# Gated-convolution tiles worked in their PSUM banks, with divisions in later slots, in a hybrid attention and convolution layer on eight cores

## The chip, the cores and the metric

The kernel runs as one program on the 8 cores of one Trainium2 chip. Each core has TensorE (PE, matrix products), VectorE (DVE), ScalarE (ACT), GpSimd (POOL), SyncE (SP, which here only issues DMAs), an SBUF memory and eight PSUM banks into which TensorE writes. The metric is the device time of the slowest core, in microseconds (us), as a median of runs. Before the change it is 621.29 us over 3 runs (619.47, 621.29 and 624.96).

## What is computed

One decoder layer over 2048 tokens of 1024 channels, in float32. The part that matters here (`cols` stands for the column ranges of one projection):

```python
h = rmsnorm(x, g_mix)
z = h @ w_in                      # gb, gc, xc (512 each), q, k, v, f_logit
y_conv = gb * causal_dwconv(gc * xc, w_conv)          # three taps
log_f  = log_sigmoid(f_logit + b_f)
y_attn = softmax(q k^T / 8 + F[t] - F[s], causal) v   # F = cumsum(log_f), 8 heads of 64
mix = concat(rmsnorm(y_conv) * g1, rmsnorm(y_attn) * g2)
x = x + mix @ w_o
u = causal_dwconv(rmsnorm(x) @ w_up, w_ffn_conv)
x = x + (silu(g) * a) @ w_down                        # a, g = halves of u
out = rmsnorm(x)
```

The norm's factor 1/rms of a token (`rstd`) is not applied to `x` but to the results: with raw products c, x and b of a token, `gb`, `gc` and `xc` are b, c and x each times `rstd`.

## The kernel before

**Work and cores.** Each core owns 256 tokens, and works on 260 with the halo of two convolutions (`W`; 258 are `Q`). Keys and values of all tokens are computed on every core. To reach float32 accuracy each operand is split into a high part (rounded, by ScalarE or VectorE) and a low part (the rest), and a product is three matmuls (`split_product`). A weight slab of 128x1024 is loaded by SyncE into one of six raw places, `Slabs.high` (ScalarE, L194) makes its high part, `Slabs.low` (GpSimd, L201) the low part. A slab needs one of four places (`PLACES`), which the product of the slab four before it releases.

**Phases.** The program has three blocks, with a barrier between them that all engines must reach: `project` (keys, values, queries and the first five convolution tiles), `attend`, and `mix_and_feed` (output projection and the feed-forward part). Within a block each engine runs its own list in the order in which the code issues it, with semaphores between the engines. On the profiled core the first barrier opens at 223.7 us and the second one at 372.9 us.

**Convolution tiles.** There are 12 products of 128x260 (`n` = 0 to 11), in four channel groups `i = n // 3` of three parts: c, x and b. The first five (`EARLY_CONV`) are made in `project`, in a ring of six PSUM banks; the other seven in `attend`, two of them ahead of everything (`CONV_ALONE`), the rest in pieces of 9 matmuls beside the first scores, in the banks of `CONV_BANKS`. `Conv.scale` (L228) multiplies each by `rstd` from PSUM into an SBUF tile (`c_gate`, `x_in`, `b_gate`). `Conv.convolve` then has five steps in SBUF: `prod = c_gate * x_in` (L238), three taps that add up in `conv_mixed` (L246 once, L248 twice), and `y = b_gate * conv_mixed` (L252). A bank is free once its tile is scaled.

**Attention.** A head has 8 groups of two key tiles; a slot is one group. `first_score` (L1068) computes unshifted scores 12 slots ahead into one pair of banks; `maximum` (VectorE, L1254 and L1256) takes them into `run_max`, and the next `first_score` waits for it. So VectorE has to come by once in every slot. At the end of a head `turn_max`, `make_shift` (L1269, L1273, L1275: the negated maximum and its high and low parts), `turn_shift` (L1109) and `place_shift` bring the maximum into rows that `score` (L1087, L1088) adds. Then come the exponential and the high part (ScalarE), the low part (`p_lo`: GpSimd L1035 in groups 0, 2, 4, 5 and 6 of a head, VectorE L1287 in the others) and `sum_values` four slots later. For pairs of heads `divide` (L1296, L1298) gives `y = num / den` in three parts, in the slots of `DIVIDE_SLOTS` of heads 3, 5 and 7. GpSimd has a slab's low part to make behind the slots 7, 15 and 23.

**Queue of SyncE in `attend`.** The keys, queries and values of heads 0 to 2, six slabs of the output weights, and from head 3 on `load_keys`, which waits until an earlier head is scored. The rows of `q_c` and `q_b` that come from the gates may be loaded only once constant rows are set (`ones_set`, GpSimd L1004 to L1009).

Of the kernel before, what the change touches and what calls it, by code (L numbers as in the profile page):

```python
# [18 lines left out]
F32 = mybir.dt.float32  # L19
# [7 lines left out]
P = 128  # L27
# [36 lines left out]
class Memory:  # L64


    def __init__(self, nc, ctx):
        self.nc, self.ctx = nc, ctx
# [33 lines left out]
EARLY_CONV = 5  # L102
SLAB = C * VC // 2

AHEAD = FIRST_CONV + EARLY_CONV + PLACES - 2
# [98 lines left out]
class Conv:  # L204


    def __init__(self, nc, m, k):
        self.nc, self.k = nc, k
        self.c_gate = m.sb("c_gate", [P, 2, W])
        self.x_in = m.sb("x_in", [P, 2, W])  # L210
        self.b_gate = m.sb("b_gate", [P, 2, Q])
        self.prod = m.sb("prod", [P, W])
        self.mixed = m.sb("conv_mixed", [P, Q])
        self.w = m.sb("w_conv", [P, TAPS, KT])
        self.rstd = m.sb("rstd_own", [P, W])
        self.scaled = m.sem("conv_scaled")
        self.step = m.sem("conv_step")

    STEPS = 2 + TAPS
# [10 lines left out]
    def convolve(self, dve, i, steps=range(STEPS)):  # L230
        v, done = self.nc.vector, self.STEPS * i
        for step in steps:
            back = step - 1
            if step == 0:
                dve.wait_ge(self.scaled, 3 * i + 3)
                if i >= 1:
                    dve.wait_ge(self.step, done)
                v.tensor_tensor(self.prod[:, :], self.c_gate[:, i % 2, :], self.x_in[:, i % 2, :],  # L238
                                ALU.mult).then_inc(self.step, 1)
            elif back < TAPS:  # L240

                weight = self.w[:, TAPS - 1 - back, i:i + 1]
                seen = self.prod[:, HALO - back:HALO - back + Q]
                dve.wait_ge(self.step, done + step)
                if back == 0:
                    v.tensor_scalar(self.mixed[:, :], seen, weight, None, ALU.mult).then_inc(self.step, 1)  # L246
                else:
                    v.scalar_tensor_tensor(self.mixed[:, :], seen, weight, self.mixed[:, :], ALU.mult,  # L248
                                           ALU.add).then_inc(self.step, 1)
            else:  # L250
                dve.wait_ge(self.step, done + step)
                v.tensor_tensor(self.k["y"][:, i, :], self.b_gate[:, i % 2, :], self.mixed[:, :],  # L252
                                ALU.mult).then_inc(self.step, 1)
# [13 lines left out]
def project(nc, k, a, d, psum, slabs, conv):  # L267

    with ExitStack() as ctx:
# [79 lines left out]
        def ring_bank(n):  # L349
            return psum[:, n % RING, :]  # L350
# [311 lines left out]
        def _(dve):  # L662
# [95 lines left out]
            for n, key in enumerate(OUTS):  # L758
# [9 lines left out]
                if key[0] == "v":  # L768
                    split_value(key)
                elif key[0] == "conv":  # L770
                    dve.wait_ge(projected, n + 1)
                    conv.scale(dve, key[1], ring_bank(n))
                    if key[1] % 3 == 2 and key[1] + 1 < EARLY_CONV:
                        conv.convolve(dve, key[1] // 3)
                else:
                    scale_key(key)
# [21 lines left out]
def attend(nc, k, a, d, psum, slabs, conv):  # L798
# [27 lines left out]
    DIVIDE_SLOTS = (0, 2, 4)  # L826
# [13 lines left out]
    CONV_BANKS = (2, 3, 4, 5, 2, 4, 6)  # L840
# [17 lines left out]
    with ExitStack() as ctx:  # L858
# [13 lines left out]
        neg_max = m.sb("neg_max", [P, SPREAD])  # L872
# [48 lines left out]
        shift_ps = psum[:, 7, 0:Q]  # L921
        mix_sum_ps = psum[:, 7, 0:Q]
# [4 lines left out]

        def conv_ps(n):
            return psum[:, CONV_BANKS[n], 0:W]
# [63 lines left out]
        def _(pool):  # L993
# [10 lines left out]
            g.memset(q_b[SHIFT:ROWS, :, :].bitcast(F32), 1.0)  # L1004
            g.memset(q_c[SHIFT:ROWS, :, :].bitcast(F32), 1.0).then_inc(ones_set, 1)
            pool.wait_ge(ones_set, 1)
            g.memset(q_c[SHIFT:F_ROW, :, :].bitcast(F32), 0.0).then_inc(ones_set, 1)
            pool.wait_ge(ones_set, 2)
            g.memset(shift[:, :, :].bitcast(F32), 0.0).then_inc(shift_zeroed, 1)  # L1009
# [29 lines left out]
        def _(pe):  # L1039
            def conv_piece(n, c):  # L1040
                if c == 0:
                    pe.wait_ge(slabs.split, KV_SLABS + first + n + 1)
                    if CONV_BANKS[n] in CONV_BANKS[:n]:
                        pe.wait_ge(conv.scaled, EARLY_CONV + CONV_BANKS.index(CONV_BANKS[n]) + 1)
                (hi, lo), (x_hi, x_lo) = slabs.place(first + n), slabs.own_x()
                end = split_product(nc, conv_ps(n), [(hi[:, c, :], lo[:, c, :], x_hi[:, c, :], x_lo[:, c, :])], c == 0,
                                    c == C - 1)
                if c == C - 1:
                    end.then_inc(slabs.conv_projected, 1)
# [24 lines left out]
            def score(n):  # L1074
# [4 lines left out]
                if n >= 2:  # L1079
                    pe.wait_ge(exp_done, n - 1)  # L1080
                else:
                    pe.wait_ge(conv.scaled, EARLY_CONV + max(i + 1 for i, b in enumerate(CONV_BANKS) if
                                                             b // PAIR == n + 1))
# [29 lines left out]
            def sum_values(n):  # L1113
                h, g = at(n)
                s = h % 2
                if g == 0:
                    pe.wait_ge(v_loaded[s], DMA * (h // 2 + 1))
                    if h == 0:
                        pe.wait_ge(values_set, 1)
                        pe.wait_ge(conv.scaled, CONV_SLABS)  # L1120
                    else:
                        pe.wait_ge(sum_taken, h)
# [105 lines left out]
        def _(dve):  # L1228
            v = nc.vector

            taps = []

            def convolve_some(steps):
                for _ in range(min(len(taps), steps)):
                    i, step = taps.pop(0)
                    conv.convolve(dve, i, [step])

            def mix_conv(n):
                if (EARLY_CONV + n) % 3 == 0:
                    convolve_some(len([i for i, _ in taps if i <= (EARLY_CONV + n) // 3 - 2]))  # L1240
                dve.wait_ge(slabs.conv_projected, n + 1)
                conv.scale(dve, EARLY_CONV + n, conv_ps(n))
                if (EARLY_CONV + n) % 3 == 2:
                    taps.extend(((EARLY_CONV + n) // 3, step) for step in range(conv.STEPS))
# [55 lines left out]

            for n in range(CONV_ALONE):
                mix_conv(n)
            scaled = CONV_ALONE
# [451 lines left out]
def build(nc, a, out):  # L1755
    with ExitStack() as ctx:
# [20 lines left out]
        conv = Conv(nc, m, k)  # L1777
# [73 lines left out]
```

## Time and profile before

| | us |
|---|---|
| median of 3 runs | 621.29 |
| the profiled execution's own time | 618.25 |
| its span on the slowest core (core 4) | 616.5 |
| spans of the other cores | 611.4 to 616.3 |
| TensorE busy | 577.2 (94%) |
| VectorE, ScalarE, GpSimd busy | 427.9, 306.2, 281.7 |

The profile comes from one execution. A span runs from the first to the last instruction of a core. An engine's busy time counts its instructions and not its waits, and a matmul row's length includes its flow through the array, so that matmuls in a row start 0.12 us apart and last 0.28 us. A bracket behind a row of a timeline says how long the engine sat idle before it and what released it; PEq L269 is the barrier between two phases. The granted clock is that of TensorE as a share of 2.4 GHz: 0.50 is its level of 1.2 GHz. In rows of single lines the three numbers are the shortest, median and longest duration in nanoseconds.

### The profile page before, as it was taken

To read this page: it belongs to the slowest core of one execution; us is meant where nothing else is said; L and a number is where in the kernel's file an instruction comes from. 1 tells how busy PE (TensorE), PEld (TensorE's weight loads), DVE (VectorE), ACT (ScalarE), POOL (GpSimd) and SP (SyncE) were. 2 spreads that over 40 slices of the span, in tenths; PEclk is the share of its full clock that TensorE was granted. 3 is DMA by queue.
4 is the path that set the end of the run, shared out by engine and by line. 5 is a ranking of instruction groups with operands and counts; after the bars stand their busy time and mean duration, and the time that the engine had idled before them with its cause. 6 is when DMAs were issued, how large, how long until landed. Compare 5 with 4: busy or idle time off the path is not lost. (4 is left out here: it accounts for less than half of the span.)

```text
span 616.5 us, 10975 instructions; the slowest of 8 cores (611.4 to 616.5 us)
## 1 busy us (share of the span) xinstructions
PE 577.2 (94%) x4244; PEld 546.2 (89%) x4244; DVE 427.9 (69%) x589; ACT 306.2 (50%) x501; POOL 281.7 (46%) x170
## 2 busy tenths in 40 slices
PE   6999999999999988999798999979999999999975
PEld 5899799899988987898798999968999999999974
DVE  2556766466545358777888876767878888887874
ACT  5726143143154422379576795644555454545443
POOL 3940020020036985157544563744655665566512
PEclk9999999999999988999899999979999999999996
DMA  8575441541836889978669934602554455445311
GB/s 235 181 205 174 168 172 69 183 158 69 270 138 177 248 191 220 288 172 210 164 138 233 258 69 142 224 18 107 203 199 158 157 205 193 151 171 205 137 35 69
DMA packets 50444, 104.23 MB, mean 169 GB/s; under 512 B 5404, under 2 KB 25532, under 8 KB 50236
## 3 DMA queue, kind: packets, MB, share of 16 engines
q1 hardware_dynamic: 50248, 103.52, 55.8%
q8 instruction: 34, 0.56, 0.4%
q14 instruction: 18, 0.15, 0.1%
q10 hardware_dynamic: 144, 0.00, 0.0%
HBM read 84.32 MB, written 19.19 MB: 168 GB/s over the span
## 5 line engine op out<-in xcount | busy, mean ns | idle before, releaser
L201 POOL TENSOR_TENSOR w_lo<-w_raw,w_hi 128x1024 fp32r<-128x1024 f32 (+1 forms) x72 | 179.3, 2509 | 147.7 <-ACT w_hi L194 137.1
L84 PE MATMUL psum<-h_hi,w_hi 128*128 128x258 f32 x352 | 103.0, 293 | 1.8 <-POOL w_lo L201 1.3
L85 PE MATMUL psum<-h_lo,w_hi 128*128 128x258 f32 x352 | 100.5, 286 | 0.0
L86 PE MATMUL psum<-h_hi,w_lo 128*128 128x258 f32 x352 | 100.0, 284 | 0.0
L194 ACT ACTIVATE w_hi<-w_raw 128x1024 fp32r<-128x1024 f32 (+1 forms) x72 | 72.9, 1048 | 19.1 <-PE psum L86 12.1
L1035 POOL TENSOR_TENSOR p_lo<-p_sb,p_hi 128x516 fp32r<-128x516 f32 x37 | 49.2, 1335 | 57.5 <-ACT p_hi L1176 57.2
L84 PE MATMUL psum<-w_hi,x_hi 128*128 128x260 f32 x256 | 73.1, 286 | 0.0
L86 PE MATMUL psum<-w_hi,x_lo 128*128 128x260 f32 x256 | 72.3, 283 | 0.0
L84 PEld LDWEIGHTS psum<-h_hi,w_hi 128*128 128x128 f32 x352 | 67.3, 191 | 5.4 <-POOL w_lo L201 4.2
L85 PE MATMUL psum<-w_lo,x_hi 128*128 128x260 f32 x256 | 72.1, 281 | 0.0
L86 PEld LDWEIGHTS psum<-h_hi,w_lo 128*128 128x128 f32 x352 | 67.7, 192 | 0.0
L85 PEld LDWEIGHTS psum<-h_lo,w_hi 128*128 128x128 f32 x352 | 67.5, 192 | 0.1
L481 POOL TENSOR_TENSOR k_lo<-k_f,k_hi 128x512 fp32r<-128x512 f32 (+1 forms) x20 | 25.3, 1265 | 86.7 <-ACT k_hi L596 86.7
L1170 ACT ACTIVATE p_sb<-psum 128x516 f32<-128x516 f32 x64 | 38.3, 598 | 35.8 <-PE psum L1088 32.4
L84 PE MATMUL psum<-x_hi,wk_hi 128*128 128x512 f32 x128 | 51.1, 400 | 3.0 <-DVE x_lo L667 3.0
L1562 PE MATMUL psum<-ff_hi,dn_hi 128*128 128x256 f32 x176 | 49.5, 281 | 4.5 <-DVE dn_lo L1738 4.5
L1256 DVE TENSOR_TENSOR run_max<-run_max,psum 128x516 f32<-128x516 f32 x56 | 38.6, 689 | 18.4 <-PE psum L1068 12.0
L86 PE MATMUL psum<-x_hi,wk_lo 128*128 128x512 f32 x128 | 49.9, 390 | 0.0
L85 PE MATMUL psum<-x_lo,wk_hi 128*128 128x512 f32 x128 | 49.9, 390 | 0.0
L1564 PE MATMUL psum<-ff_lo,dn_hi 128*128 128x256 f32 x176 | 49.3, 280 | 0.0
L1566 PE MATMUL psum<-ff_hi,dn_lo 128*128 128x256 f32 x176 | 49.3, 280 | 0.0
L1732 DVE TENSOR_TENSOR ff<-u_sb,s_sb 128x256 f32<-128x256 f32 x22 | 34.3, 1557 | 20.8 <-ACT s_sb L1645 20.8
(194 smaller groups left out, 1627.1 us busy)
## 6 DMA issues: line engine op xcount, KB each, us to landing
w_raw<-in_w_up SPq DMA_DIRECT2D x44, 512.0 KB, 5.1
dn_raw<-in_w_down SPq DMA_DIRECT2D x22, 512.0 KB, 3.7
v_d<-v_st SPq DMA_DIRECT2D x16, 512.0 KB, 2.8
w_raw<-in_w_own SPq DMA_DIRECT2D x16, 512.0 KB, 7.2
v_h<-v_d SPq DMA_DIRECT2D x8, 1024.0 KB, 8.8
x_raw<-in_x_chunks SPq DMA_DIRECT2D x15, 512.0 KB, 6.1
k_hi_d<-k_hi SPq DMA_DIRECT2D x16, 256.0 KB, 2.1
k_lo_d<-k_lo SPq DMA_DIRECT2D x16, 256.0 KB, 2.7
```

The lines of the kernel that those rows point to most:

```text
L84: nc.tensor.matmul(out, l_hi, r_hi, start=start and n == 0, stop=False)
L85: nc.tensor.matmul(out, l_hi, r_lo, start=False, stop=False)
L86: last = nc.tensor.matmul(out, l_lo, r_hi, start=False, stop=stop and n == len(parts) - 1)
L194: self.nc.scalar.activation(hi, raw, ACT.Copy).then_inc(self.hi_ready, 1)
L201: self.nc.gpsimd.tensor_tensor(lo, raw, hi.bitcast(F32), ALU.subtract).then_inc(self.split, 1)
L1035: g.tensor_tensor(p_lo[:, n % SPLIT_RING, :, :], p_sb[:, n % P_RING, :, :], p_hi[:, n % SPLIT_RING, :, :].bitcast(F32), ALU.subtract).then ...
L1170: nc.scalar.activation(p_sb[:, n % P_RING, :, :], score_ps(n), ACT.Exp).then_inc(exp_done, 1)
L1256: v.tensor_tensor(run_max[:, :, :], run_max[:, :, :], first_ps, ALU.max).then_inc(maxed, 1)
L1562: nc.tensor.matmul(to, dn_hi[:, f % 2, cols], ff_hi[:, f % 2, :], start=f == 0 and c % 2 == 0, stop=False, skip_group_check=True)
L1564: nc.tensor.matmul(to, dn_hi[:, f % 2, cols], ff_lo[:, f % 2, :], start=False, stop=False, skip_group_check=True)
L1566: end = nc.tensor.matmul(to, dn_lo[:, f % 2, cols], ff_hi[:, f % 2, :], start=False, stop=last, skip_group_check=True)
L1732: v.tensor_tensor(ff[:, f % 2, :], u_sb[:, 2 * f % 4, :], s_sb[:, f % 2, :], ALU.mult) \
```

## The change

**In the PSUM banks.** `Conv.scale` multiplies c by `rstd_sq`, the squared factor, into the SBUF tile `c_gate`, now one buffer; x is multiplied by that tile in place in its PSUM bank and is then the whole product `prod`; b is multiplied by `rstd` in place. The taps read the bank, and `y` reads b's bank. `x_in`, `b_gate` and `prod` go, and with them one of five steps of each group, four instructions in all. `rstd_sq` is one new instruction in `project`. A bank of x is now held until the third tap and one of b until `y`; `CONV_BANKS` and TensorE's waits follow (`released`).

**Order on VectorE.** The taps of a group follow its x tile, not its b tile, and the taps of group 1 stand at the head of `attend`.

**Shift.** `neg_max` lies in PSUM bank 7, beside the turned maxima.

**Divisions.** `DIVIDE_SLOTS` goes from (0, 2, 4) to (2, 3, 4).

**Constant rows.** VectorE sets them, where GpSimd did.

**Slabs.** `AHEAD` falls from 11 to 10: the high and low parts of own slab 10, the second one that TensorE needs in `attend`, are made there and not in `project`.

```diff
+CONV_BANKS = (3, 4, 5, 3, 2, 4, 6)
-AHEAD = FIRST_CONV + EARLY_CONV + PLACES - 2
+AHEAD = FIRST_CONV + EARLY_CONV + 1
...
-    def scale(self, dve, n, bank):
+    def scale(self, dve, n):
         i, part = n // 3, n % 3
-        if i >= 2:
-            dve.wait_ge(self.step, self.STEPS * (i - 1))
-        to = (self.c_gate, self.x_in, self.b_gate)[part]
-        lo = HALO if part == 2 else 0
-        self.nc.vector.tensor_tensor(to[:, i % 2, :], bank[:, lo:W], self.rstd[:, lo:W], ALU.mult).then_inc(self.scaled, 1)
+        v, bank = self.nc.vector, self.product(n)
+        if part == 0:
+            if i >= 1:
+                dve.wait_ge(self.scaled, 3 * i - 1)
+            v.tensor_tensor(self.c_gate[:, :], bank, self.rstd_sq[:, :], ALU.mult).then_inc(self.scaled, 1)
+        elif part == 1:
+            dve.wait_ge(self.scaled, 3 * i + 1)
+            v.tensor_tensor(bank, bank, self.c_gate[:, :], ALU.mult).then_inc(self.scaled, 1)
+        else:
+            gate = bank[:, HALO:W]
+            v.tensor_tensor(gate, gate, self.rstd[:, HALO:W], ALU.mult).then_inc(self.scaled, 1)
...
+            seen = self.product(3 * i + 1)[:, HALO - back:HALO - back + Q]
+            if back == 0:
+                v.tensor_scalar(self.mixed[:, :], seen, weight, None, ALU.mult).then_inc(self.step, 1)
             else:
+                v.scalar_tensor_tensor(self.mixed[:, :], seen, weight, self.mixed[:, :], ALU.mult,
+                                       ALU.add).then_inc(self.step, 1)
+        else:
+            v.tensor_tensor(self.k["y"][:, i, :], self.product(3 * i + 2)[:, HALO:W], self.mixed[:, :],
+                            ALU.mult).then_inc(self.step, 1)
+    def released(self, pe, n):
+        i, part = n // 3, n % 3
+        if part == 0:
+            pe.wait_ge(self.scaled, n + 1)
+        else:
+            pe.wait_ge(self.step, self.STEPS * i + (TAPS if part == 1 else TAPS + 1))
...
                 if key == ("k", last, KT - 1):
+                    gate_lows()
                     dve.wait_ge(rstd_copied, 1)
-                    gate_lows()
+                    v.tensor_tensor(conv.rstd_sq[:, :], conv.rstd[:, :], conv.rstd[:, :],
+                                    ALU.mult).then_inc(rstd_copied, 1)
...
-    DIVIDE_SLOTS = (0, 2, 4)
+    DIVIDE_SLOTS = (2, 3, 4)
...
-        neg_max = m.sb("neg_max", [P, SPREAD])
+        neg_max = psum[:, 7, SPREAD * P:SPREAD * P + SPREAD]
...
+            v.memset(q_b[SHIFT:ROWS, :, :].bitcast(F32), 1.0)
+            v.memset(q_c[SHIFT:ROWS, :, :].bitcast(F32), 1.0).then_inc(ones_set, 1)
+            dve.wait_ge(ones_set, 1)
+            v.memset(q_c[SHIFT:F_ROW, :, :].bitcast(F32), 0.0).then_inc(ones_set, 1)
+            v.memset(shift[:, :, :].bitcast(F32), 0.0).then_inc(shift_zeroed, 1)
+            convolve_some(TAPS)
             for n in range(CONV_ALONE):
                 mix_conv(n)
+                convolve_some(1)
```

VectorE at the start of `attend`, from the barrier (the two branches) to the third `run_max`, before:

```order
L269 UNCONDITIONAL_BRANCH
L1227 UNCONDITIONAL_BRANCH
L228 TENSOR_TENSOR b_gate<-psum,rstd_own 128x258
L228 TENSOR_TENSOR c_gate<-psum,rstd_own 128x260
L1254 COPY run_max<-psum 128x516
L238 TENSOR_TENSOR prod<-c_gate,x_in 128x260
L246 TENSOR_SCALAR conv_mixed<-prod,w_conv 128x258
L1256 TENSOR_TENSOR run_max<-run_max,psum 128x516
L248 SCALAR_TENSOR_TENSOR conv_mixed<-prod,w_conv,conv_mixed 128x258 x2
L1256 TENSOR_TENSOR run_max<-run_max,psum 128x516
```

and with the change:

```order
L1313 MEMSET q_b 6x774
L1314 MEMSET q_c 6x774
L1316 MEMSET q_c 2x774
L1317 MEMSET shift 128x210
L252 TENSOR_SCALAR conv_mixed<-psum,w_conv 128x258
L254 SCALAR_TENSOR_TENSOR conv_mixed<-psum,w_conv,conv_mixed 128x258 x2
L240 TENSOR_TENSOR psum<-psum,rstd_own 128x258
L257 TENSOR_TENSOR y<-psum,conv_mixed 128x258
L234 TENSOR_TENSOR c_gate<-psum,rstd_own_squared 128x260
L1266 COPY run_max<-psum 128x516
L1268 TENSOR_TENSOR run_max<-run_max,psum 128x516 x2
```

The taps and `y` of group 1 now stand ahead of the first maximum, and no convolution step stands between the first three maxima.

VectorE in slots 24 to 28, where head 3 has its divisions (`rden`, `y<-num,rden`), before:

```order
L1256 TENSOR_TENSOR run_max<-run_max,psum 128x516
L1296 RECIPROCAL rden<-den 128x86
L1298 TENSOR_TENSOR y<-num,rden 128x86
L1256 TENSOR_TENSOR run_max<-run_max,psum 128x516
L1287 TENSOR_TENSOR p_lo<-p_sb,p_hi 128x516
L1256 TENSOR_TENSOR run_max<-run_max,psum 128x516
L1296 RECIPROCAL rden<-den 128x86
L1298 TENSOR_TENSOR y<-num,rden 128x86
L1256 TENSOR_TENSOR run_max<-run_max,psum 128x516
L1261 TENSOR_TENSOR top<-run_max 128x258
L1287 TENSOR_TENSOR p_lo<-p_sb,p_hi 128x516
```

and with the change:

```order
L1268 TENSOR_TENSOR run_max<-run_max,psum 128x516 x2
L1299 TENSOR_TENSOR p_lo<-p_sb,p_hi 128x516
L1268 TENSOR_TENSOR run_max<-run_max,psum 128x516
L1308 RECIPROCAL rden<-den 128x86
L1310 TENSOR_TENSOR y<-num,rden 128x86
L1268 TENSOR_TENSOR run_max<-run_max,psum 128x516
L1273 TENSOR_TENSOR top<-run_max 128x258
L1299 TENSOR_TENSOR p_lo<-p_sb,p_hi 128x516
L1308 RECIPROCAL rden<-den 128x86
L1310 TENSOR_TENSOR y<-num,rden 128x86
```

The first division has left slot 24. The second one stands in slot 27, behind a low part of the same slot.

## Rows read from the trace of the kernel before

**Rows 1.** the page, busy time and share of the span of each engine

```profile
PE 577.2 (94%) x4244; PEld 546.2 (89%) x4244; DVE 427.9 (69%) x589; ACT 306.2 (50%) x501; POOL 281.7 (46%) x170
```

**Rows 2.** spans and granted clock of two of the eight cores

```profile
core 4: 616.5 us, clock 0.976
core 6: 615.7 us, clock 0.972
```

**Rows 3.** TensorE's waits, core 4, 200 to 400 us: total, times, longest

```profile
PE psum L1068 <- DVE run_max L1256: 7.6, 5, 3.7
PE psum L1109 <- DVE shift L1275: 2.9, 3, 1.3
PE psum L1068 <- DVE run_max L1254: 1.1, 1, 1.1
PE psum L1068 <- DMA q_b<-gate_rows: 0.9, 1, 0.9
```

**Rows 4.** windows, core 4: length, busy times, granted clock, DMA share, GB/s

```profile
224.90:228.30 3.40, 3.40 (x19) 3.40 (x18) 0.00 (x0) 0.86 (x1) 3.29 (x4) 0.51 0.81 195
238.20:241.90 3.70, 3.70 (x20) 3.70 (x20) 1.88 (x4) 2.30 (x3) 2.81 (x2) 0.55 1.13 264
303.40:310.10 6.70, 6.66 (x30) 6.37 (x31) 3.86 (x7) 1.88 (x4) 0.00 (x0) 0.50 0.41 87
244.00:264.00 20.00, 18.21 (x142) 16.81 (x141) 16.44 (x32) 5.64 (x11) 2.76 (x2) 1.00 1.05 278
```

**Rows 5.** timeline, phase boundary, core 4: start, duration, instruction, idle before

```profile
216.83 2.38 DVE L246 TENSOR_SCALAR conv_mixed<-prod,w_conv 128x258 f32<-128x258 f32 x1
219.24 3.02 DVE L248 SCALAR_TENSOR_TENSOR conv_mixed<-prod,w_conv,conv_mixed 128x258 f32<-128x258 f32 x2
222.98 0.42 DVE L228 TENSOR_TENSOR x_in<-psum,rstd_own 128x260 f32<-128x260 f32 x1
223.72 0.36 PE L84 MATMUL psum<-wk_hi,w_hi 128*128 128x260 f32 x1 [2.38 <-PEq L269]
```

**Rows 6.** timeline of the first scores, core 4, VectorE and TensorE

```profile
233.64 2.33 DVE L246 TENSOR_SCALAR conv_mixed<-prod,w_conv 128x258 f32<-128x258 f32 x1
236.62 0.51 PE L1068 MATMUL psum<-q_c,k_b 70*128 70x258 f32 x2 [2.56 <-DVE run_max L1256]
```

**Rows 7.** timeline, core 4: subtract at 270, division at 299, GpSimd beside it

```profile
269.95 2.14 DVE L1287 TENSOR_TENSOR p_lo<-p_sb,p_hi 128x516 fp32r<-128x516 f32 x1
298.60 4.19 DVE L1298 TENSOR_TENSOR y<-num,rden 128x86 f32<-128x86 f32 x1
299.11 2.35 POOL L201 TENSOR_TENSOR w_lo<-w_raw,w_hi 128x1024 fp32r<-128x1024 f32 x1
301.42 1.26 POOL L1035 TENSOR_TENSOR p_lo<-p_sb,p_hi 128x516 fp32r<-128x516 f32 x1
```

**Rows 8.** single lines, core 4: count, shortest/median/longest ns, first and last start

```profile
L709 DVE SCALAR_TENSOR_TENSOR v_st<-psum,rstd_col,v_st x32: 472/480/487, 47.6 to 173.9; 128x256 fp32r<-128x256 f32 x32
L1275 DVE TENSOR_TENSOR shift<-neg_max,shift x8: 160/161/1270, 252.0 to 357.1; 86x3 fp32r<-86x3 f32 x8
L1004 POOL MEMSET q_b<- x1: 742/742/742, 223.7 to 223.7; 6x774 f32 x1
```

**Rows 9.** core 6: wait, window, divisions; core 5: boundary, window

```profile
PE psum L1068 <- DVE run_max L1256: 5.2, 6, 2.7
298.00:315.00 17.00, 15.06 (x109) 14.19 (x109) 15.71 (x23) 11.79 (x23) 10.88 (x9) 0.90 0.80 173
L1298 DVE TENSOR_TENSOR y<-num,rden x9: 248/668/1349, 300.0 to 362.5; 128x86 f32<-128x86 f32 x9
224.70 0.36 PE L84 MATMUL psum<-wk_hi,w_hi 128*128 128x260 f32 x1 [1.42 <-PEq L269]
225.00:229.00 4.00, 4.00 (x36) 4.00 (x35) 0.43 (x1) 2.80 (x3) 3.88 (x5) 1.00 0.59 138
```

**Rows 10.** timeline of the SyncE queue, core 4: the loads of head 3 begin

```profile
266.66 0.58 SPq L954 DMA_DIRECT2D k_b<-k_hi_d  x1
```

More of the change, by code:

```diff
@@ L204, with __init__ @@
 class Conv:
[L207 to L212, printed above, removed]
+    STEPS = TAPS + 1
+    def __init__(self, nc, m, k, psum):
+        self.nc, self.k, self.psum = nc, k, psum
+        self.c_gate = m.sb("c_gate", [P, W])
         self.mixed = m.sb("conv_mixed", [P, Q])
@@ L230, in convolve @@
-    def convolve(self, dve, i, steps=range(STEPS)):
-        v, done = self.nc.vector, self.STEPS * i
[L232 to L249, printed above, removed]
-            else:
-                dve.wait_ge(self.step, done + step)
-                v.tensor_tensor(self.k["y"][:, i, :], self.b_gate[:, i % 2, :], self.mixed[:, :],
-                                ALU.mult).then_inc(self.step, 1)
@@ new lines, in convolve @@
+    def convolve(self, dve, i, back):
+        v, done = self.nc.vector, self.STEPS * i
+        dve.wait_ge(self.scaled, 3 * i + (3 if back == TAPS else 2))
+        if done + back > 0:
+            dve.wait_ge(self.step, done + back)
+        if back < TAPS:
+            weight = self.w[:, TAPS - 1 - back, i:i + 1]
+            seen = self.product(3 * i + 1)[:, HALO - back:HALO - back + Q]
+            if back == 0:
+                v.tensor_scalar(self.mixed[:, :], seen, weight, None, ALU.mult).then_inc(self.step, 1)
+            else:
+                v.scalar_tensor_tensor(self.mixed[:, :], seen, weight, self.mixed[:, :], ALU.mult,
[3 more added lines that the diff above has]
+                            ALU.mult).then_inc(self.step, 1)
@@ L258, with last_in @@
+    def released(self, pe, n):
[4 more added lines that the diff above has]
+            pe.wait_ge(self.step, self.STEPS * i + (TAPS if part == 1 else TAPS + 1))
+    def last_in(self, bank, end):
+        return max(n for n in range(end) if self.bank(n) == bank)
 OUTS = []
@@ L771, in _ @@
                     dve.wait_ge(projected, n + 1)
-                    conv.scale(dve, key[1], ring_bank(n))
-                    if key[1] % 3 == 2 and key[1] + 1 < EARLY_CONV:
-                        conv.convolve(dve, key[1] // 3)
+                    if key[1] == 0:
+                        dve.wait_ge(rstd_copied, 2)
+                    conv.scale(dve, key[1])
+                    if key[1] % 3 == 2:
+                        for back in range(conv.STEPS):
+                            conv.convolve(dve, key[1] // 3, back)
                 else:
@@ L1229, in _ @@
             v = nc.vector
-            taps = []
+            taps = [(EARLY_CONV // 3, back) for back in range(TAPS)]
             def convolve_some(steps):
                 for _ in range(min(len(taps), steps)):
-                    i, step = taps.pop(0)
-                    conv.convolve(dve, i, [step])
+                    conv.convolve(dve, *taps.pop(0))
             def mix_conv(n):
-                if (EARLY_CONV + n) % 3 == 0:
-                    convolve_some(len([i for i, _ in taps if i <= (EARLY_CONV + n) // 3 - 2]))
+                i, part = (EARLY_CONV + n) // 3, (EARLY_CONV + n) % 3
                 dve.wait_ge(slabs.conv_projected, n + 1)
-                conv.scale(dve, EARLY_CONV + n, conv_ps(n))
-                if (EARLY_CONV + n) % 3 == 2:
-                    taps.extend(((EARLY_CONV + n) // 3, step) for step in range(conv.STEPS))
+                conv.scale(dve, EARLY_CONV + n)
+                if part == 1:
+                    taps.extend((i, back) for back in range(TAPS))
+                elif part == 2:
+                    taps.append((i, TAPS))
             def maximum(n):
```

29 lines of the change are left out of this document (12 added, 17 removed).

## The prediction, as recorded before the changed kernel was timed

> **What bounds the kernel now.** I read the page's busy times first. TensorE is busy for 94% of the span [rows 1], so time can only come out of its idle stretches, and out of the stretches in which it runs at half its clock. All eight cores do the same work, and the metric is the slowest one: core 4 with 616.5 us, core 6 close behind with 615.7 [rows 2]. So each term is asked twice, for core 4 and for a core like core 6.
>
> Then TensorE's waits between 200 and 400 us, the part of the program that the change touches [rows 3]. The large ones are waits for VectorE: 7.6 us for the running maximum, 2.9 for the shift, 1.1 for the first maximum of a head. Beside them stands the barrier, 2.38 us [rows 5]. The timelines show what VectorE did meanwhile. It was not short of time; single instructions of it took many times their usual length while GpSimd was in a subtract:
> - at the barrier a tap took 2.38 us and two further ones 3.02, and VectorE's last tile ended at 223.40, 2.1 us after TensorE's last matmul (223.72 less 2.38 is 221.34) [rows 5];
> - in the first slots `prod` and a tap that took 2.33 us stood between two maxima, and TensorE stood still for 2.56 us [rows 6];
> - in slot 24 a multiply of 128x86 took 4.19 us, ending as GpSimd's last subtract of a row of them ended (301.42 plus 1.26 is 302.68), and TensorE stood still for 3.7 us [rows 3, 7];
> - the shift's third instruction takes 0.16 us as a rule and 1.27 at worst [rows 8].
>
> All of these read two SBUF tiles, or work from one SBUF tile to another. VectorE instructions that read PSUM and one SBUF tile never stretch: 32 of 0.472 to 0.487 us [rows 8], and 0.42 for a tile's scaling [rows 5]. That is the mechanism on which I stake the forecast.
>
> The windows add the second half of the price [rows 4]. After each of the three long stops the granted clock fell to 0.50, its 1.2 GHz level: for 3.4 us after the barrier, for 3.7 after the second stop, for 6.7 after the third. A stretch at 0.50 does half its work, so these cost 1.7, 1.7 and 3.35 us more. On core 5 the barrier's stop was 1.42 us long, and in the 4 us behind it the clock was 1.00 [rows 9].
>
> **The change part by part**, with core 4's numbers.
>
> *Barrier.* VectorE's steps of group 0 now read PSUM: three taps and `y` at 0.42 to 0.49 each, in place of 5.4 us of taps alone. It is done long before TensorE ends, and its last tile follows TensorE's last product: 221.34 plus 0.42 is 221.8. The barrier opened 0.3 us after VectorE's end and will again, at 222.15: 1.5 us earlier. TensorE's stop shrinks to 0.8 us, which by rows 9 brings no fall of the clock: 1.7 more.
>
> *Slab 10.* Its high part (about 1 us) and low part (2.35 to 2.4, as [rows 7]) now follow the barrier, so TensorE can begin its second tile 3.7 us after it, and is ready at 2.9. Cost 0.75. Were its first tile slower, the cost would be less: 0 to 0.75.
>
> *Constant rows.* Three memsets took 0.74 us each on GpSimd [rows 8], and SyncE reached the load that waits for them 2.8 us after the barrier. VectorE's price is not in the trace; between GpSimd's 0.74 and three times its 0.42 for 260 elements, three of them take 2.2 to 3.8 us, and the loads start 0 to 1.0 later. I take 0, as TensorE's two tiles before the first score last until 6.6. The three taps that come next, 1.4 us, delay no maximum.
>
> *First slots.* No convolution step stands between the first maxima, and none contends any more. The 2.56 us go, and the 1.7 at low clock. The small stop of 1.1 at a head's first maximum came behind a stretched tap and goes too. In all 5.35. What VectorE writes into PSUM has no row here; I take 0.42 as for writes to SBUF; twice that on each of 20 such steps would still lie beside matmuls.
>
> The Trainium skill has a rule against this edit, on the page "VectorE: DVE Perf Modes", section "Why PSUM operands drop a tier": an operand in PSUM rules out the mode in which a one-source float32 operation runs twice as fast. By that page the first tap of each group is slower from PSUM. No wait hangs on it.
>
> *Third stop.* Slot 24's division leaves the place behind the slab's subtract. Core 4 gains 3.7 plus 3.35, 7.05 in all. What is next in line there is VectorE's own low part in slot 25, which will meet the same subtract. After slab 7 this was 2.14 us [rows 7]. Against it too: in slots 25 to 29 of heads 3 and 5 VectorE has now something extra in every slot, and slot 27 holds a maximum, a low part and a division, more than in any slot before. I take 1.0 for both, between nothing and half of the block of 2.14 in each of the two heads. Core 6 has no such long stop: its longest wait is 2.7 us and the other five sum to 2.5 [rows 9], where core 4's other three sum to 7.6 - 3.7 - 2.6 = 1.3. The 1.2 between them is what it lost here at most, and its clock was 0.90 over 17 us, which is 1.7. So core 6 gains 2.9 less 1.0.
>
> Here the page "SBUF — State Buffer" of the Trainium skill, section "Who interferes with whom", says that the later of the two engines blocks until the first one's instruction has finished. The 4.19 us row disagrees: it spans the ends of two GpSimd instructions. By the page a division would lose 2.35 us at most, by the row a whole run of subtracts. The row decides, and a rival is made from it below.
>
> *Shift.* `neg_max` in PSUM leaves one SBUF tile to each instruction. Of 2.9 us of waits [rows 3] I take 2.4.
>
> *Squared factor.* One instruction of two SBUF reads in `project`, perhaps behind a running subtract: 0.4 to 2.8 us of VectorE, while TensorE has a ring of six banks ahead of it. Nothing.
>
> *Loads.* What is gained must not run into the DMA queues. From 244 to 264 us they are full, share 1.05 [rows 4], with the output weights in them; head 3's keys are issued at 266.66 into empty queues [rows 10]. With attention some 7 us earlier they are issued at 259 to 260, and the queues drain at 264 less 1.5. So 0 to 3 us of waiting, and key loads of later heads, one of which was late by 0.9 before [rows 3], lose slack. I take 1.5.
>
> **Sum.** Core 4: 1.5 + 1.7 - 0.75 + 5.35 + 7.05 - 1.0 + 2.4 - 1.5 = 14.75, to 601.7. Core 6: the same with 2.9 in place of 7.05 is 10.6, to 605.1. The slowest core then is one like core 6, and 616.5 less 605.1 is 11.4. The profiled execution took 618.25 (its span and 1.75 around it) and would take 607; the median of the runs is 3.0 higher, so 621.3 less 11.4 gives **610 us**.
>
> **The rivals.**
>
> 1. *The loads take the place of VectorE.* The queues drain as above, head 3's keys come 3 us late instead of in time, and the later five heads wait 0.9 each as one did [rows 3], with one stop long enough for a fall of the clock, 1.7. That is 9.2 less the 1.5 already in the sum: 617.7. For it speaks the share of 1.05, against it that only one of seven heads waited on core 4. Chance 0.10.
>
> 2. *It does not do what it says.* VectorE contends all the same, as its taps still read `conv_mixed` and a pointer to a weight in SBUF. Then the barrier stays and with it 3.2 us, half of the 5.35 comes back and the shift's 2.4: 610.0 + 3.2 + 2.7 + 2.4 = 618.3. Against it stand 32 rows of just that form (PSUM, pointer, SBUF tile) that never stretched [rows 8], though GpSimd was seldom busy beside them. Chance 0.07.
>
> 3. *Slower: whole runs of subtracts block three times.* Divisions in slots 26, 27 and 28 fall among GpSimd's subtracts, which sit in groups 0, 2, 4, 5 and 6, and the low part in slot 25 falls behind the slab. Each block like that of 4.19 us costs 3.7 on TensorE and 3.35 at low clock. Two of them give 610 + 14.1 - 1.0 = 623, no change; from the third one on it is slower: 630. For it speaks that VectorE got no turn between subtracts in slot 24; against it, that on core 6 none of nine divisions took over 1.35 us, and 0.67 in the median [rows 9]. Chance 0.04.
>
> 4. *More is gained.* The slowest core gains as core 4 does: 601.7 + 1.75 + 3.0 = 606.5. If besides no load is late and nothing is lost by the crowded slots, 2.5 less: 604. Chance 0.09.
>
> **How the numbers follow.** The forecast, 606 to 614, has 0.70. The range runs from 604 to 617: it takes in rival 4 and most of the distance to rivals 1 and 2, as a mixture of a late load and the forecast is likelier than either bound. One measurement of this kernel tells about 1% from no change, 6.2 us, so faster is below 615.1. Faster: 0.70 + 0.09, and 0.04 from mild forms of rivals 1 and 2, is 0.83. Slower 0.04, the rest 0.13.
>
> **What would show it.** Right: `psum<-psum,c_gate` and the taps at 0.4 to 0.5 us each, whatever GpSimd does; TensorE's stop at the barrier under 1.2 us and a clock of 1.00 behind it; no wait over 1 us for the maximum in the first 12 slots; the shift's instructions at 0.16; attention ending some 9 us or more sooner on every core. Wrong: stretched rows with a PSUM operand; waits for DMA of several us in front of first scores of heads 2 to 4; a clock at 0.50 behind stops of 1 us; divisions of over 2 us in slots 26 to 28. The whole falls if the slowest core's time is set by something behind attention, where cores differ by 2 us already.

## The result: no gain, and what the profile after shows

The changed kernel took 623.77 us in the median of 20 runs (619.49 to 649.80), the kernel before 621.39 beside it (20 runs). The ratio is 1.0045, with a 95% interval of 1.0025 to 1.0065; it leaves out executions in a slower state, such as one of 650 us in which cores 0 to 3 have a mean clock of .82 to .86, and the counts below leave out those with a core under .90. The forecast was 610, with a range of 604 to 617. By the bound of 1% this is no change; if anything it is a little slower. The profiled execution took 623.04 us, 4.8 more than that of before.

The cores' spans and mean clocks of that execution, to be laid beside [rows 2]:

```profile
core 1: 614.4 us, clock 0.979
...
core 4: 620.5 us, clock 0.934
core 5: 621.3 us, clock 0.927
core 6: 614.8 us, clock 0.980
```

Two things differ. Four cores (2 to 5) ran at a mean clock of .93, spans 620.3 to 621.3. The other four are not faster either: 614.4 to 619.2, where the eight cores of before took 611.4 to 616.5.

TensorE's waits between 200 and 400 us, first core 4 and then core 6 (waited for: total us, times, longest), as [rows 3, 9] for before:

```profile
PE psum L1080 <- DVE run_max L1268: 5.9, 7, 2.6
PE psum L1080 <- DMA q_b<-gate_rows: 4.8, 3, 2.5
PE psum L84 <- PEq L286: 0.8, 1, 0.8
PE psum L1099 <- DMA k_a<-k_lo_d: 0.6, 1, 0.6
```

```profile
PE psum L1080 <- DMA q_b<-gate_rows: 5.4, 2, 5.1
PE psum L1080 <- DVE run_max L1268: 4.6, 7, 1.4
PE psum L1099 <- DMA k_a<-k_lo_d: 2.0, 1, 2.0
```

The shift has left the list (2.9 us before), the barrier's stop shrank from 2.4 to 0.8, the maximum waits fell from 8.7 (7.6 and 1.1 for a head's first) to 6.2 (5.9 and 0.3). In their place stand key loads: 5.4 and 7.4 us in sum, against 0.9 before on core 4.

The long stops of core 4 from the barrier to 340 us, from TensorE's timeline (start, us, ..., in brackets the idle time before and what ended it):

```profile
225.59 0.36 PE L84 MATMUL psum<-wk_hi,w_hi 128*128 128x260 f32 x1 [0.80 <-PEq L286]
233.83 0.50 PE L1080 MATMUL psum<-q_c,k_b 70*128 70x258 f32 x2 [1.49 <-DMA q_b<-gate_rows]
252.88 0.38 PE L1080 MATMUL psum<-q_c,k_b 70*128 70x258 f32 x1 [1.09 <-DVE run_max L1268]
275.64 0.80 PE L1080 MATMUL psum<-q_c,k_b 70*128 70x258 f32 x2 [2.53 <-DMA q_b<-gate_rows]
306.73 0.39 PE L1080 MATMUL psum<-q_c,k_b 70*128 70x258 f32 x1 [2.61 <-DVE run_max L1268]
336.00 0.50 PE L1080 MATMUL psum<-q_c,k_b 70*128 70x258 f32 x2 [0.80 <-DMA q_b<-gate_rows]
```

The 2.56 us of [rows 6] have no successor. The third stop [rows 3, 7] is still there, with 2.61 us, and head 3's keys come 2.53 late.

VectorE's rows around the barrier (core 4) show that the new instructions cost what was assumed: 0.44 for a product written into PSUM, 0.37 for a first tap and 0.48 for each of the next two (1.08 for both with the gap between them), though GpSimd was in subtracts from 226.75 to 236.19, and 0.70 for a memset:

```profile
224.82 0.44 DVE L237 TENSOR_TENSOR psum<-psum,c_gate 128x260 f32<-128x260 f32 x1 [2.45 <-PE psum L86]
225.77 0.70 DVE L1313 MEMSET q_b<- 6x774 f32 x1 [0.51 <-PEq L286]
228.47 0.37 DVE L252 TENSOR_SCALAR conv_mixed<-psum,w_conv 128x258 f32<-128x258 f32 x1
228.94 1.08 DVE L254 SCALAR_TENSOR_TENSOR conv_mixed<-psum,w_conv,conv_mixed 128x258 f32<-128x258 f32 x2
```

The third stop has a new owner. First VectorE, then GpSimd, on core 4 of the changed kernel (the maximum that TensorE waits for starts at 306.00, behind the low part):

```profile
302.01 4.06 DVE L1299 TENSOR_TENSOR p_lo<-p_sb,p_hi 128x516 fp32r<-128x516 f32 x1
```

```profile
298.08 3.86 POOL L1047 TENSOR_TENSOR p_lo<-p_sb,p_hi 128x516 fp32r<-128x516 f32 x3 [1.89 <-ACT p_hi L1188]
301.90 2.39 POOL L202 TENSOR_TENSOR w_lo<-w_raw,w_hi 128x1024 fp32r<-128x1024 f32 x1
304.25 1.27 POOL L1047 TENSOR_TENSOR p_lo<-p_sb,p_hi 128x516 fp32r<-128x516 f32 x1
```

VectorE's own low part started 0.1 us after the slab's subtract and ended at 306.07, 0.55 after GpSimd's second one (304.25 plus 1.27 is 305.52). So it stood for both of them, as the division did in [rows 7].

Last the feed stage, 420 to 575 us, on core 1 and on core 4 of the changed kernel (length, busy times of TensorE, its loads, VectorE, ScalarE and GpSimd, granted clock, DMA share, GB/s):

```profile
420.00:575.00 155.00, 153.97 (x1257) 150.77 (x1256) 125.46 (x157) 79.31 (x124) 91.08 (x36) 1.00 0.49 183
```

```profile
420.00:575.00 155.00, 154.77 (x1162) 154.56 (x1162) 122.31 (x154) 76.68 (x120) 86.46 (x34) 0.81 0.48 174
```

In the same time core 4 does 1162 matmuls where core 1 does 1257. Cores 2 to 5 are like core 4. From the second barrier to the end they take 249.4 to 251.3 us, the other four 243.5 to 245.2.

### Where the time went, from barrier to barrier

I measured each core from the first barrier's opening to the second's ("attention"), and summed in it TensorE's waits of 0.2 us or more by what ended them. The entries are means over the eight cores of one profiled execution, in us. The stop at the barrier ends with its opening, so it lies in the column of the first barrier and not in attention. The last two columns are the time of the first barrier and the time from the second one to the end. The rows below the second belong to the experiments.

| kernel | attention | barrier | DMA | maximum | shift | first barrier | second barrier to end |
|---|---|---|---|---|---|---|---|
| before | 144.8 | 2.3 | 0.8 | 7.0 | 2.4 | 224.4 | 244.9 |
| changed | 145.9 | 0.9 | 6.2 | 5.8 | 0 | 225.5 | 247.3 |
| before again (first experiment) | 144.0 | 1.9 | 1.0 | 6.9 | 2.1 | 223.4 | 246.4 |
| before with the new division slots | 145.8 | 2.1 | 0.7 | 8.2 | 3.1 | 224.4 | 247.8 |
| changed, tiles moved back | 144.7 | 0.8 | 5.3 | 6.0 | 0 | 222.7 | 245.0 |
| changed, loads in another order | 143.8 | 1.1 | 5.6 | 5.2 | 0 | 225.5 | 247.3 |

The change removed 5 us of waits for VectorE and the barrier (1.4, 1.2 and 2.4), and waits for loads grew by 5.4. Around attention the kernel lost 1.0 us ahead of it and 2.4 us behind it. Differences of under 1 us between two rows say little: the two profiles of the kernel before differ by 0.8 in attention and 1.5 behind it.

The half clock did not go either. Between the barriers TensorE's clock is 0.50 for 8.9 us of a core before (7.6 in the second profile of that kernel) and for 10.2 in the changed kernel, on average. Half of the part of it in which TensorE worked is what it costs: 4.2 us before (3.5), 4.2 changed. What left the barrier and the first slots stands at head 3's first scores now: on seven of eight cores TensorE waited 2.5 to 5.2 us for head 3's keys at about 276 us (the expectations below name four cores), and on all seven the clock fell to 0.50 for 6.8 us around the end of that wait. On core 4 (length, busy times, granted clock, DMA share, GB/s):

```profile
274.90:281.70 6.80, 6.06 (x28) 6.02 (x29) 2.01 (x3) 3.40 (x8) 2.37 (x3) 0.50 1.06 235
```

### Why 512-column matmuls are slower ahead of attention

TensorE's work in `project` ended at 223.5 to 225.7 us on the eight cores, 2.4 later on average than before, though the diff changes nothing that TensorE does there. Grouped by shape, core 0, 60 to 220 us, the changed kernel:

```profile
L84 PE MATMUL psum<-x_hi,wk_hi 128*128 128x512 f32 x94 | 37.7, 401 | 0.0
L86 PE MATMUL psum<-x_hi,wk_lo 128*128 128x512 f32 x95 | 37.5, 395 | 0.0
L85 PE MATMUL psum<-x_lo,wk_hi 128*128 128x512 f32 x94 | 37.2, 395 | 0.0
```

In the kernel before these three means are 399, 389 and 390 ns. Where such matmuls follow each other without a gap they start 0.227 us apart before and 0.231 to 0.234 after, 0.2325 in the mean, on every core and with the granted clock at 1.00 in both. The projection has 384 of them; at 5.5 ns more each they make 2.1 of the 2.4 us. The 260-column ones did not change (285 and 283 ns in both).

### The profile page after: what moved, and what is told of

The parts are those of the page before. It is cut to its first block and busy times, and to the rows that moved or that the text cites. A ratio compares the mean times of both kernels' runs of the same rounds, so it can differ in the third digit from the quotient of the medians.

```text
span 621.3 us, 10988 instructions; the slowest of 8 cores (614.4 to 621.3 us)
## 1 busy us (share of the span) xinstructions
PE 592.0 (95%) x4244; PEld 562.7 (91%) x4244; DVE 414.8 (67%) x590; ACT 307.5 (49%) x501; POOL 278.0 (45%) x166
## 5 line engine op out<-in xcount | busy, mean ns | idle before, releaser
L84 PE MATMUL psum<-h_hi,w_hi 128*128 128x258 f32 x352 | 106.4, 302 | 1.2 <-POOL w_lo L202 0.8
L85 PE MATMUL psum<-h_lo,w_hi 128*128 128x258 f32 x352 | 105.5, 300 | 0.0
L86 PE MATMUL psum<-h_hi,w_lo 128*128 128x258 f32 x352 | 105.4, 300 | 0.0
L84 PEld LDWEIGHTS psum<-h_hi,w_hi 128*128 128x128 f32 x352 | 75.0, 213 | 1.9 <-POOL w_lo L202 1.2
L85 PEld LDWEIGHTS psum<-h_lo,w_hi 128*128 128x128 f32 x352 | 75.1, 213 | 0.1
L86 PEld LDWEIGHTS psum<-h_hi,w_lo 128*128 128x128 f32 x352 | 74.9, 213 | 0.0
L1581 PE MATMUL psum<-ff_hi,dn_hi 128*128 128x256 f32 x176 | 52.5, 298 | 0.3 <-DVE dn_lo L1757 0.3
L1583 PE MATMUL psum<-ff_lo,dn_hi 128*128 128x256 f32 x176 | 52.4, 298 | 0.0
L1585 PE MATMUL psum<-ff_hi,dn_lo 128*128 128x256 f32 x176 | 52.4, 298 | 0.0
L1659 ACT ACTIVATE u_sb<-z_sb,w_ffn_conv 128x256 f32<-128x256 f32 x44 | 20.9, 506 | 62.1 <-DVE z_sb L1737 62.1
```

The source lines that it names most:

```text
L84: nc.tensor.matmul(out, l_hi, r_hi, start=start and n == 0, stop=False)
L85: nc.tensor.matmul(out, l_hi, r_lo, start=False, stop=False)
L86: last = nc.tensor.matmul(out, l_lo, r_hi, start=False, stop=stop and n == len(parts) - 1)
L1581: nc.tensor.matmul(to, dn_hi[:, f % 2, cols], ff_hi[:, f % 2, :], start=f == 0 and c % 2 == 0, stop=False, skip_group_check=True)
L1583: nc.tensor.matmul(to, dn_hi[:, f % 2, cols], ff_lo[:, f % 2, :], start=False, stop=False, skip_group_check=True)
L1585: end = nc.tensor.matmul(to, dn_lo[:, f % 2, cols], ff_hi[:, f % 2, :], start=False, stop=last, skip_group_check=True)
```

## The experiments

Theories after the comparison: (A) the change moved the tiles in SBUF, and their places slow the 512-column matmuls and bring the low clock of the feed stage; (B) these two belong to the chip and the moment; (1) inside attention the key loads took the place of VectorE; (2) the new division slots did not remove the third stop but gave it to the low part of slot 25. The four kernels ran on one chip, three rounds each.

### The kernel before, as a control

No edit.

> The kernel before, unchanged, as a control: its execution is profiled beside the variants on one chip, and the span and mean clock of each of its cores are listed for every run. In the profile of the changed kernel cores 2 to 5 ran the feed stage at a granted clock of 0.81 over 420 to 575 us (mean clock .93, spans to 621), and the 512-column matmuls of the projection started 0.2335 us apart, where the kernel before shows 0.2273 and no core under .97. Theory A (both belong to the changed kernel: its denser TensorE stream or its SBUF layout brings them): every core of this control stays at .965 to .98 in nearly all runs, with 0.2273 us between matmuls. Theory B (both belong to the chip and the moment, not to the kernel): cores at .93 appear here as often as in the changed kernel, in half of the runs or more, and the spacing is 0.2335.

Measured: ratio 0.9994 (0.9961 to 1.0027). The profiled execution has a lowered pair, in the kernel before. Its spans and clocks:

```profile
core 4: 617.6 us, clock 0.933
core 5: 618.4 us, clock 0.932
core 6: 610.0 us, clock 0.981
```

Cores 4 and 5 take 251.3 and 251.2 us behind the second barrier, where the rest take 243.0 to 245.2. So the low clock does not belong to the changed kernel alone. In every run on record it takes two neighbouring cores (0 and 1, 2 and 3, 4 and 5, 6 and 7) together. The runs list each core's mean clock, so I counted pairs below .945:

```
kernel                          pairs lowered    mean span, pair free / lowered
before (both groups of runs)     27 of 160        613.9 / 620.2
changed                          32 of 76         614.7 / 620.8
changed, tiles moved back         3 of 36         612.2 / 620.5
before, new division slots       13 of 40         616.5 / 622.1
changed, loads reordered         13 of 40         614.2 / 619.8
```

A lowered pair ends about 6 us later. The kernel before is met by it in 23 of 40 runs, the changed one in 18 of 19. In the 17 runs of before without one the mean time is 620.4 us, in those with one 623.4. The spacing of the 512-column matmuls was 0.227 us on all cores, the first profile's level. So B holds for the existence of the low clock, and the spacing belongs to the changed kernel, as A says; for how often the low clock comes neither is decided.

### The changed kernel with its tiles moved back

```
+        self.pad = m.sb("pad_conv", [P, 1296])
...
+        pad = m.sb("pad_max", [P, SPREAD])
```

> The changed kernel with one unused tile of 5184 bytes per partition where the convolution's tiles stood before and one of 12 bytes in place of neg_max, so that every later tile lies in SBUF where it lies in the kernel before. Theory A1 (the layout slows the projection's matmuls and brings the clock of 0.81 in the feed stage): the projection ends 2.4 us earlier on each core than in the changed kernel (223 rather than 225.5), no core has a mean clock near .93, the slowest span is 613 to 616, ratio to the kernel before .985 to .993. Theory A2 (the denser stream of the change brings the low clock, whatever the layout): the same as the changed kernel, ratio 1.000 to 1.007, cores at .93 remain. Theory B (chip and moment): the same ratio to the kernel before as the changed kernel would show here, cores at .93 in both kernels.

Measured: 620.46 us, ratio 0.9965 (0.9937 to 0.9993). The same rows as above, core 0, 60 to 220 us:

```profile
L84 PE MATMUL psum<-x_hi,wk_hi 128*128 128x512 f32 x93 | 37.1, 399 | 0.0
L86 PE MATMUL psum<-x_hi,wk_lo 128*128 128x512 f32 x94 | 36.6, 389 | 0.0
L85 PE MATMUL psum<-x_lo,wk_hi 128*128 128x512 f32 x94 | 36.6, 389 | 0.0
```

The means are back at 399 and 389, and the first barrier opens at 222.7 us on average, 2.8 earlier than in the other variant of the changed kernel that ran beside it (225.5). Two unused tiles are the whole difference to the changed kernel, and the order of loads in which that other variant differs begins only behind the barrier. The spacing is back at 0.227 us on all eight cores, and 0.232 in the other variant. So the place of tiles in SBUF is shown to be the cause of this part: 2.8 us on average, of which 2.1 are the spacing itself. Which tiles, and why a place matters, was not tried.

None of its cores was lowered in the profiled execution, and 3 of 36 pairs in all. This is what A1 expects, and the slowest span is 615.6, but the ratio misses its .985 to .993, and the kernel before with new division slots has the places of before too, and there 13 of 40 were lowered. The places of tiles alone do not explain the counts.

Attention stays at 144.7. On core 6, its slowest one, the waits are those of the changed kernel:

```profile
PE psum L1082 <- DMA q_b<-gate_rows: 8.1, 3, 4.8
PE psum L1082 <- DVE run_max L1270: 5.8, 7, 2.6
```

The window of the same core from the barrier to 352 us shows the DMA engines at .94:

```profile
222.00:352.00 130.00, 115.60 (x895) 110.90 (x894) 92.85 (x160) 79.53 (x142) 68.03 (x48) 0.95 0.94 210
```

### The kernel before with the new division slots alone

```
-    DIVIDE_SLOTS = (0, 2, 4)
+    DIVIDE_SLOTS = (2, 3, 4)
```

> The kernel before with one part of the change alone: divisions in slots 2, 3 and 4 of a head rather than 0, 2 and 4. The prediction's term for this part (third stop) was 7.05 less 1.0 us on a core like core 4 and 2.9 less 1.0 on one like core 6, so 2 to 6 us less: ratio .990 to .997. Rival (VectorE's low part in slot 25 meets the same subtract of GpSimd and stands as long, as the changed kernel shows with 4.05 us for it and a stop of TensorE of 2.6 us on cores 0, 1, 4 and 5): a stop of about 2.6 us stays near 302 us with half clock behind it, and the ratio is .998 to 1.003.

Measured: 623.84 us, ratio 1.0029 (0.9995 to 1.0063). The rival is right, and the stop is not only kept but longer on most cores. VectorE and GpSimd on core 4:

```profile
298.38 4.06 DVE L1287 TENSOR_TENSOR p_lo<-p_sb,p_hi 128x516 fp32r<-128x516 f32 x1
```

```profile
294.45 3.86 POOL L1035 TENSOR_TENSOR p_lo<-p_sb,p_hi 128x516 fp32r<-128x516 f32 x3 [1.89 <-ACT p_hi L1176]
298.27 2.39 POOL L201 TENSOR_TENSOR w_lo<-w_raw,w_hi 128x1024 fp32r<-128x1024 f32 x1
300.62 1.26 POOL L1035 TENSOR_TENSOR p_lo<-p_sb,p_hi 128x516 fp32r<-128x516 f32 x1
```

Over cores, the third stop was 3.7 us on two of eight cores in each profile of the kernel before and 0.94 to 1.00 on the other six (mean 1.65). With the new slots it is 2.6 on six cores and 1.35 on two (mean 2.29), the same as in the changed kernel. With the old slots a division stands ahead of the low part, which on most cores then began later, in the middle of GpSimd's run. On core 4 of the control:

```profile
298.33 0.63 DVE L1298 TENSOR_TENSOR y<-num,rden 128x86 f32<-128x86 f32 x1
...
299.48 2.27 DVE L1287 TENSOR_TENSOR p_lo<-p_sb,p_hi 128x516 fp32r<-128x516 f32 x1
```

There the low part stood for 2.27 us, not 4.06. Attention is 145.8 us on average against 144.0 in the control and 144.8 in the first profile. So this part of the change, which the prediction gave 1.9 to 6 us, gains nothing and by the waits costs: against the control 1.3 us for maxima and 1.0 for the shift. That the time is longer is not shown, as the interval of its ratio just includes 1; the forecast ratio of .990 to .997 lies outside it.

### The changed kernel with the output weights' loads given out later

```
-            for n in range(FIRST_O, FIRST_O + RAW):
-                slabs.load(sp, KV_SLABS + n)
+            slabs.load(sp, KV_SLABS + FIRST_O)
...
+                if h == 2:
+                    slabs.load(sp, KV_SLABS + FIRST_O + 1)
                 load_values(h)
+                if h in (2, 3):
+                    for n in range(FIRST_O + 2 * h - 2, FIRST_O + 2 * h):
+                        slabs.load(sp, KV_SLABS + n)
```

> The changed kernel with the loads of the output weights given out in another order on SyncE: of the six slabs that it issued in one row at 248 us, one stays there and the other five go behind the loads of heads 2 and 3. In the changed kernel head 3's first scores waited 2.5 to 5.2 us for their keys at about 275 us on four cores and ran at half clock behind it. Theory 1 (that wait costs the slowest core 3 to 6 us): the wait goes or falls below 1 us on every core, attention is 3 to 6 us shorter on cores 0, 1, 4 and 6, and the time falls by 2 to 5 us against the changed kernel. Theory 2 (the feed stage at clock 0.81 sets the slowest core, whatever attention saves, since there TensorE waits less for VectorE the slower it is): the wait goes, attention is shorter, and the time moves by under 2 us.

Measured: 622.82 us, ratio to before 1.0007 (0.9974 to 1.0041). Head 3's keys are no longer late, but the next ones are. Core 3, long stops of TensorE:

```profile
284.09 0.39 PE L1084 MATMUL psum<-q_c,k_b 70*128 70x258 f32 x1 [0.94 <-DVE run_max L1272]
290.56 0.80 PE L1084 MATMUL psum<-q_c,k_b 70*128 70x258 f32 x2 [4.52 <-DMA q_b<-gate_rows]
```

Its windows around that stop, with the DMA share as the number before the last:

```profile
276.00:282.00 6.00, 6.00 (x51) 5.83 (x50) 4.51 (x8) 5.52 (x11) 5.88 (x5) 1.00 1.06 319
282.00:288.00 6.00, 3.10 (x22) 2.55 (x21) 3.76 (x5) 5.26 (x8) 2.58 (x2) 0.99 1.08 212
288.00:294.00 6.00, 3.44 (x16) 3.40 (x17) 0.70 (x1) 2.11 (x5) 1.27 (x1) 0.50 1.08 207
```

The stop moved 15 us on, behind two slabs of output weights that were given out at 271.34, 6 us ahead of head 4's keys (277.74). The clock is at 0.50 in the window that holds its end. Waits for loads sum to 5.6 us on average, hardly less than 6.2. Attention is 143.8, 2.1 less than in the changed kernel, and most of the difference is not the loads: waits for maxima fell by 0.6, as much as those for loads, and the cost of the half clock by 0.8. The third stop shrank to 0.63 on all cores. GpSimd's subtracts reached slot 24 in another rhythm and VectorE's low part stood for 2.1 us only (core 1). It came up elsewhere: on cores 1 and 4 there is a stop of 2.2 us some 61 us behind the barrier, where a low part stood for 4.11 behind slot 15's slab. That the waits for loads go with the amount ahead in the queues, not with that one row of six issues, fits this but was not tried with fewer bytes. The time settles nothing between the two theories: from the ratio of the changed kernel, 1.0045, to 1.0007 is 2.4 us, but the two were measured against the kernel before at different times and the intervals overlap. The load waits, which both theories expected to go, did not. In the profiled execution four of eight cores were lowered in the feed stage, cores 0 to 3, and the slowest, 620.8, is one of them.

## Why the prediction was wrong, step by step

- *Barrier:* right. TensorE's stop is 0.80 us on six cores, 1.05 and 1.40 on the other two, and from 225.60 to 228.30 the clock of core 4 is 1.00.
- *Slab 10:* right in mechanism; TensorE waited 0.5 us for its low part on average, not 0.75.
- *Constant rows:* right. The memsets take 0.70 us each on VectorE, 2.4 us from the start of the first to the end of the third, inside the bounds. SyncE gives out the last of head 0's loads (`q_b<-gate_rows`) 3.2 us behind the barrier, as before (225.59 to 228.79, and 223.72 to 226.94 before, core 4). Head 0's first scores waited for loads for 0.8 to 1.9 us on six cores (0.7 to 1.1 on four before, 0.6 to 1.9 on four in the control), but not through the memsets: the loads were given out as early and landed later. That belongs to *Loads*.
- *First slots:* the mechanism held. No instruction of the convolution steps with a PSUM operand stretched: taps took 0.37 to 0.49 us, products 0.42 to 0.44, on every core. A first tap, which the prediction expected to be slower from PSUM, took 0.35 from SBUF when it did not stretch, and from PSUM 0.37 in one of the four groups and 0.48 in the others. And the stop 13 us behind the barrier (2.1 to 3.4 on all cores of the control) is gone on all, and up to 250 us no wait of 0.7 us or more is left but those for loads. Rival 2 falls. The size was off: a stop of 1.1 us for a maximum stays at 252.88, and the taps' new slots bring small ones, so all waits for maxima fell by 1.2 us on average.
- *Third stop:* this step failed. It was given +6.05 on a core like core 4 and +1.9 on one like core 6. The prediction named the low part in slot 25 as next in line, but gave it and the crowded slots 1.0 us together, from the block of 2.14 behind slab 7. It blocked for 4.06, nearly the 4.19 of the division's block, on six of eight cores, and the mean third stop went from 1.65 to 2.29 us. The division was thus not the cause of the stop; being first in the queue it took the block. That two of eight cores show 3.7 and six 0.94 was visible in the traces of before, and I had read only cores 4 and 6 for it.
- *Shift:* right. Its waits are gone, 2.4 of 2.4.
- *Squared factor:* TensorE did not wait for that instruction. But the convolution's edit, which took `x_in`, `b_gate` and `prod` away and half of `c_gate`, moved the other tiles, and this cost 2.8 us on average. The prediction had no step for where tiles lie.
- *Loads:* this step failed in its size: the price was far too small, 1.5 us where the cores lost 5.4 more to loads than before, and a fall of the clock at the longest. I bounded it by the drain of one queue at 264 us. But from 225 to 350 us the DMA share is already .88 to .96 on the cores of the kernel before, and .91 to .99 in the kernels built on the change, at 209 to 223 GB/s in all. What TensorE does sooner, the loads for the next heads do not. This is rival 1, held at .10, and of all waits it changed the outcome most. Its time of 617.7 lay 6 us too low, as the layout and the feed stage came on top.
- *Half clock:* this step failed. The sum took back 1.7 behind the barrier and 1.7 in the first slots on every core, and 3.35 on core 4 or 1.7 on core 6 at the third stop, 5.1 to 6.75 us. On average nothing came back: 4.2 us before, 4.2 after. The falls at the barrier (four cores) and in the first slots (seven) went, new ones came at head 3's keys on seven cores, and at the third stop there are four where there were five. The prediction also read the fall behind the barrier from core 4 alone; on cores 0, 1 and 7 of before the stop was as long (2.2 us) and the clock behind it 1.00.
- *The base:* I took the slowest core from one execution in which no pair was lowered. In 23 of 40 runs of the same kernel one was, behind attention, and the slowest core is then mostly one at about 620 us. The prediction said that it would fall if something behind attention set the slowest core. It did fall there in part: cores free of it run to 614.7 us on average (613.9 before), lowered ones to 620.8.

As for the Trainium skill's page "SBUF — State Buffer", section "Who interferes with whom", by which the later engine waits until the first one's instruction has finished: three more rows (4.06, 4.06 and 4.11 us) each span the ends of two GpSimd instructions. The measurement decides. By the page the low part would have waited until 304.29 at most, where the first one ended (301.90 plus 2.39), by the row until 305.52.

**What stays open.** Why pairs are lowered to 0.81 in the feed stage, and why more often in the changed kernel (32 of 76) than before (27 of 160): the part that the chip, the moment or the arrival of the cores has in it was not told apart, as the changed kernel itself did not run beside the control. Which tile's place slows the matmuls. Whether attention shortens once fewer weights are moved in it, which would show that the full DMA engines cause the load waits, and whether moving the third slab out of slot 23 pays: neither was tried. No version beat both kernels by more than 1%; the changed kernel with its tiles moved back is the best, at 0.9965.

## What to carry to other kernels

When an instruction is blocked behind another engine's run of work, look for the next instruction of the same kind in its queue before moving it: here the block went to that one, at nearly full length. Before pricing the removal of waits, read the DMA share over the whole stage; here it was .92 on average, and the time saved came back as waits for the loads. Count a fall of the clock as saved only if no other stop takes the place of the one removed. When an edit drops or adds an SBUF tile, keep the places of the others in a control (an unused tile does it), and compare every core of several runs, since one execution does not show which core will be the slowest.

## What the hardware showed unexpectedly

- The place of tiles in SBUF changed the spacing of 128x512 matmuls from 0.227 to 0.2325 us, at full granted clock and with the same instructions; the 128x260 ones did not change.
- Two neighbouring cores at a time ran the feed stage at a granted clock of 0.81 to 0.82. There TensorE was busy for 154.8 of 155 us; on free cores it was busy for 153.6 to 154.9, so its busy share does not tell the two apart.
- With a load wait of 4.52 us came a clock of 0.50, as with the stops for VectorE in [rows 4]; it fell at about 288 us, inside the wait, which ended at 290.56. Stops of equal length differed: in the 6 us behind the third stop of 2.6 us in the changed kernel the clock was 1.00 on cores 1 and 4, 0.72 on cores 0, 2 and 7, and 0.50 on core 5.
